# Stick-breaking attention from the farthest key block to the nearest, with the output multiplied by each block's total factor

### What does this kernel compute?

```python
z = jnp.einsum('bhtd,bhsd->bhts', q_blk, k_blk).astype(jnp.float32) * scale
strict = s_pos < t_pos
log_beta = jax.nn.log_sigmoid(z)
log_1m_beta = jnp.where(strict, jax.nn.log_sigmoid(-z), 0.0)
between = lax.cumsum(log_1m_beta, axis=3, reverse=True) - log_1m_beta
weights = jnp.where(strict, jnp.exp(log_beta + between), 0.0)
outs.append(jnp.einsum('bhts,bhsv->bhtv', weights.astype(v.dtype), v_blk))
```

### Which lines change?

Key blocks are walked from the farthest to the nearest. For each block TensorE makes, beside the triangle product, the block's total (minus ones, 64 columns for each head, into one bank for both). ScalarE's exponential turns it into a factor, GpSimd multiplies the output in SBUF by it, and VectorE adds the block's own output product, which now goes to a single bank in every step. The farthest block of a chunk is copied by VectorE instead. The running sums on GpSimd, the second pair of products on the logits' banks, and ScalarE's copies are gone. VectorE's last three additions stand behind the mean squares of two tiles that it makes for the next stage.

```diff
@@ -458,31 +458,36 @@
 
...
 
         SB_CHUNKS = [(pair, c) for pair in range(2) for c in range(2)]
-        STICK_BANKS, STICK_OUT = banks[0:6], banks[6:8]
...
+        STICK_BANKS, STICK_TOTALS, STICK_OUT = banks[0:6], banks[6], banks[7]
...
 
         def stick_bank(b, hh):
             return STICK_BANKS[(2 * b + hh) % len(STICK_BANKS)]
 
-        def stick_output(pair, c):
-
-            return O[:, 4 * c:4 * c + 4, SB0 + P * pair:SB0 + P * (pair + 1)]
+        def stick_output(pair, c, t0=0):
+
+            return O[:, 4 * c + t0 // P:4 * c + 4, SB0 + P * pair:SB0 + P * (pair + 1)]
+
+        def in_tiles(x):
+
+            return x.rearrange("p (i n) -> p i n", n=P)
 
         def sb_blocks(c):
 
 
-            n = 4 * c + 4
-            first = lambda j: max(0, (j - 4 * c) * P)
-            return [(n - 1 - j, j, first(j), first(j + 1)) for j in reversed(range(n))]
+            return [(j, max(0, (j - 4 * c) * P)) for j in range(4 * c + 4)]
+
+        def totals_before(b):
+
+            return sum(SB_STEPS[x][3] > 0 for x in range(b))
 
         SB_STEPS = [(x, *SB_CHUNKS[x], *block) for x in range(len(SB_CHUNKS)) for block in sb_blocks(SB_CHUNKS[x][1])]
 
@@ -1058,12 +1063,11 @@
             linear_over.append(4 * phases[0])
 
 
-            Q, K, V, L, W, R = sb_area()
+            Q, K, V, L, W, F = sb_area()
             weights("stick_qk")
-            sums = 0
             for b in range(len(SB_STEPS) + 2):
                 if b < len(SB_STEPS):
-                    x, pair, c, at, j, t0, above = SB_STEPS[b]
+                    x, pair, c, j, t0 = SB_STEPS[b]
                     for hh in range(2):
                         d = slice(64 * hh, 64 * hh + 64)
                         if b >= 3:
@@ -1072,31 +1076,30 @@
                                   Q[d, pair, c * HALF + t0:(c + 1) * HALF], start=True, stop=True, skip_group_check=True)\
                             .then_inc(stick_logits, 1)
                 if b >= 2:
-                    x, pair, c, at, j, t0, above = SB_STEPS[b - 2]
+                    x, pair, c, j, t0 = SB_STEPS[b - 2]
                     if b == 2:
                         pe.wait_ge(values_in, 16)
-                    if at == 0 and x >= 2:
-                        pe.wait_ge(stick_out_free, x - 1)
+                    else:
+                        pe.wait_ge(stick_added, b - 2)
                     pe.wait_ge(stick_exp, 2 * (b - 2) + 2)
                     for hh in range(2):
                         h = 2 * pair + hh
-                        ins = pe.matmul(STICK_OUT[x % 2][64 * hh:64 * hh + 64, t0:HALF], V[:, j, h * 64:h * 64 + 64],
-                                        W[b % 2][hh][:, t0:HALF], start=(at == 0), stop=True, skip_group_check=True)
-                    if j == 0:
-                        ins.then_inc(stick_out, 1)
+                        ins = pe.matmul(STICK_OUT[64 * hh:64 * hh + 64, t0:HALF], V[:, j, h * 64:h * 64 + 64],
+                                        W[b % 2][hh][:, t0:HALF], start=True, stop=True, skip_group_check=True)
+                    ins.then_inc(stick_out, 1)
                 if 1 <= b <= len(SB_STEPS):
-                    x, pair, c, at, j, t0, above = SB_STEPS[b - 1]
+                    x, pair, c, j, t0 = SB_STEPS[b - 1]
                     for hh in range(2):
-                        bank = stick_bank(b - 1, hh)
                         pe.wait_ge(stick_logs_done, 2 * (b - 1) + hh + 1)
-                        ins = pe.matmul(bank[:, t0:HALF], const("negtri"), L[(b - 1) % 3][hh][:, t0:HALF],
-                                        start=False, stop=True, skip_group_check=True)
-                        if at:
-                            sums += 1
-                            pe.wait_ge(stick_sums, sums)
-                            ins = pe.matmul(bank[:, above:HALF], const("negones"), R[at % 2][hh][:, above:HALF],
-                                            start=False, stop=True, skip_group_check=True)
-                        ins.then_inc(stick_weights, 1)
+                        pe.matmul(stick_bank(b - 1, hh)[:, t0:HALF], const("negtri"), L[(b - 1) % 3][hh][:, t0:HALF],
+                                  start=False, stop=True, skip_group_check=True).then_inc(stick_weights, 1)
+                    if j:
+                        if totals_before(b - 1):
+                            pe.wait_ge(stick_kept, totals_before(b - 1))
+                        for hh in range(2):
+                            ins = pe.matmul(STICK_TOTALS[64 * hh:64 * hh + 64, t0:HALF], const("negones")[:, 0:64],
+                                            L[(b - 1) % 3][hh][:, t0:HALF], start=True, stop=True, skip_group_check=True)
+                        ins.then_inc(stick_totals, 1)
             next_phase()
 
 
@@ -1824,35 +1827,31 @@
             linear("b")
             next_phase()
 
-            Q, K, V, L, W, R = sb_area()
+            Q, K, V, L, W, F = sb_area()
             act.preload_act_table_set("natural_log_exp_and_others")
-            for b in range(len(SB_STEPS) + 3):
+            for b in range(len(SB_STEPS) + 1):
                 if b < len(SB_STEPS):
-                    _, _, _, _, _, t0, _ = SB_STEPS[b]
+                    x, _, _, j, t0 = SB_STEPS[b]
                     for hh in range(2):
                         l = L[b % 3][hh][:, t0:HALF]
                         act.wait_ge(stick_abs, 2 * b + hh + 1)
                         do(l, l, ACT.Exp, scale=-1.0)
                         func(l, l, ACT.Ln, bias=1.0).then_inc(stick_logs, 1)
-                if 1 <= b <= len(SB_STEPS):
-                    _, _, _, _, _, t0, _ = SB_STEPS[b - 1]
+                if 1 <= b:
+                    _, _, _, j, t0 = SB_STEPS[b - 1]
                     for hh in range(2):
                         act.wait_ge(stick_weights, 2 * (b - 1) + hh + 1)
                         func(W[(b - 1) % 2][hh][:, t0:HALF], stick_bank(b - 1, hh)[:, t0:HALF], ACT.Exp).then_inc(stick_exp, 1)
-                if b >= 3:
-                    x, pair, c, _, j, _, _ = SB_STEPS[b - 3]
-                    if j == 0:
-                        if x == 0:
-                            for stored in stage_stored:
-                                act.wait_ge(stored, 16 * 14)
-                        if x == len(SB_CHUNKS) - 1:
-                            hear("dve")
-                            do(rstd[:, 0:16], rstd[:, 0:16], ACT.Ln)
-                            do(rstd[:, 0:16], rstd[:, 0:16], ACT.Exp, scale=-0.5)
-                            tell("dve")
-                        act.wait_ge(stick_out, x + 1)
-                        func(stick_output(pair, c), cut(STICK_OUT[x % 2], 4), ACT.Copy).then_inc(stick_out_free, 1)
-            act.wait_ge(stick_out_free, len(SB_CHUNKS))
+                    if j:
+                        n = totals_before(b - 1)
+                        act.wait_ge(stick_totals, n + 1)
+                        if n >= 2:
+                            act.wait_ge(stick_faded, n - 1)
+                        func(F[n % 2][:, t0:HALF], STICK_TOTALS[:, t0:HALF], ACT.Exp).then_inc(stick_kept, 1)
+            hear("dve")
+            do(rstd[:, 0:16], rstd[:, 0:16], ACT.Ln)
+            do(rstd[:, 0:16], rstd[:, 0:16], ACT.Exp, scale=-0.5)
+            tell("dve")
             next_phase()
 
 
@@ -2387,16 +2386,34 @@
             linear("b")
             next_phase()
 
-            Q, K, V, L, W, R = sb_area()
+            Q, K, V, L, W, F = sb_area()
             shut = const("shut")
-            for b, (_, _, c, at, j, t0, _) in enumerate(SB_STEPS):
+
+            def stick_added_up(b):
+
+                x, pair, c, j, t0 = SB_STEPS[b]
+                o = stick_output(pair, c, t0)
+                dve.wait_ge(stick_out, b + 1)
+                if j:
+                    dve.wait_ge(stick_faded, totals_before(b) + 1)
+                    dve.tensor_tensor(o, o, in_tiles(STICK_OUT[:, t0:HALF]), ALU.add).then_inc(stick_added, 1)
+                else:
+                    for stored in stage_stored if pair else ():
+                        dve.wait_ge(stored, 16 * 14)
+                    dve.tensor_copy(o, in_tiles(STICK_OUT)).then_inc(stick_added, 1)
+
+            for b, (_, _, c, j, t0) in enumerate(SB_STEPS):
                 for hh in range(2):
                     z, l = stick_bank(b, hh), L[b % 3][hh][:, t0:HALF]
                     dve.wait_ge(stick_logits, 2 * b + hh + 1)
                     if j >= 4 * c:
                         tt(z[:, t0:t0 + P], z[:, t0:t0 + P], shut, ALU.add)
+                    if b >= 3:
+                        dve.wait_ge(stick_totals, totals_before(b - 2))
                     dve.tensor_scalar(l.bitcast(U32), z[:, t0:HALF].bitcast(U32), 0x7FFFFFFF, None, ALU.bitwise_and)\
                         .then_inc(stick_abs, 1)
+                if b >= 3:
+                    stick_added_up(b - 3)
                 for hh in range(2):
                     z, l = stick_bank(b, hh), L[b % 3][hh][:, t0:HALF]
```

(47 more changed lines are left out.)

### Where does the old version spend its time?

One profiled execution on the slowest core, in us unless ns is written; L12 is line 12 of the kernel. 1 busy time (PEld: TensorE's weight loads), 2 busy tenths in 40 slices (PEclk: granted clock), 3 DMA queues, 4 the chain that ended last, 5 costly groups with the idle time before them and its releaser, 6 DMA issues.

```text
span 2122.0 us, 37952 instructions
## 1 busy us (share of the span) xinstructions
PE 2041.1 (96%) x15648; PEld 1164.8 (55%) x15648; DVE 914.3 (43%) x1510; ACT 572.8 (27%) x1046; POOL 319.9 (15%) x288
## 2 busy tenths in 40 slices
PE   7999999999999999998999999899899999999997
PEld 6466555765433445453446554465566666666653
DVE  2435553455555753586556553344611111111114
ACT  3123231423564221242122321143111111111213
POOL 0204333325231003004000010000100000000002
PEclk9999999999999999999999999999999999999999
DMA  9321131202404023600030301000899999999996
GB/s 356 112 80 36 54 115 29 96 26 85 130 0 149 30 87 69 168 1 1 0 119 11 119 1 43 20 31 40 322 383 402 413 406 411 410 404 410 400 365 248
DMA packets 109403, 349.00 MB, mean 164 GB/s; under 512 B 20264, under 2 KB 59584, under 8 KB 96256
## 3 DMA queue, kind: packets, MB, share of 16 engines
q1 hardware_dynamic: 65632, 280.23, 34.0%
q0 software_dynamic: 13312, 44.31, 6.4%
q10 hardware_dynamic: 30368, 23.23, 3.3%
HBM read 311.82 MB, written 41.29 MB: 166 GB/s over the span
## 4 chain that ended last, share of the span: by engine, by line
PE 86%; DVE 7%; ACT 4%; issue 1%; DMA 1%; POOL 1%; ACTq 0%; DVEq 0%; POOLq 0%; PEldq 0%
PE bank L693 19%; PE bank L1503 16%; PE bank L700 11%; PE bank L873 9%; PE bank L1519 8%; ACT work L1623 3%; PE bank L960 2%; PE bank L899 2%; PE bank L1296 1%; PE bank L1092 1%; PE bank L768 1%; PE bank L1509 1%; PE bank L1494 1%; DVE work L2139 1%; DVE O L2139 1%
## 5 line engine op out<-in xcount | busy, mean ns | idle before, releaser
L693 PE MATMUL bank<-slots,HT 128*128 128x512 f32 (+2 forms) x832 | 295.3, 511 | 1.7 <-DVEq L144 1.1
L1623 ACT ACTIVATE work<-bank 128x512 f32<-128x512 f32 (+6 forms) x225 | 117.0, 525 | 387.9 <-PE bank L693 102.8
L693 PEld LDWEIGHTS bank<-slots,HT 128*128 128x128 f32 x832 | 146.4, 190 | 134.0 <-issue 128.7
L1623 ACT ACTIVATE HT<-bank 64x256 f32<-64x256 f32 (+2 forms) x215 | 92.7, 431 | 428.7 <-PE bank L1503 279.1
L1623 ACT ACTIVATE work<-work 128x1024 f32<-128x1024 f32 (+7 forms) x199 | 158.6, 808 | 169.7 <-DVEq L144 114.6
L1503 PE MATMUL bank<-slots,HT 128*32 128x256 f32 x3136 | 173.0, 379 | 2.5 <-DVE HT L2887 1.3
L2893 DVE TENSOR_TENSOR HT<-HT,bank 64x256 f32<-64x256 f32 x97 | 41.1, 423 | 301.2 <-ACT HT L1623 301.2
L1503 PE MATMUL bank<-work,HT 128*32 128x256 f32 x3072 | 168.7, 379 | 0.0
L3007 POOL TENSOR_TENSOR work<-work 128x1024 f32<-128x1024 f32 (+4 forms) x80 | 120.3, 1503 | 241.2 <-DVEq L144 151.0
L1503 PEld LDWEIGHTS bank<-slots,HT 128*32 128x32 f32 x3136 | 105.4, 110 | 67.1 <-issue 3.7
L1503 PEld LDWEIGHTS bank<-work,HT 128*32 128x32 f32 x3072 | 101.1, 110 | 64.6
(11 more groups left out here) (317 smaller groups left out, 2953.7 us busy)
## 6 DMA issues: line engine op xcount, KB each, us to landing
slots<-in_w_e_gate_dram SPq DMA_DIRECT2D x17, 2048.0 KB
slots<-in_w_e_up_dram SPq DMA_DIRECT2D x17, 2048.0 KB, 15.8
slots<-in_w_e_down_dram SPq DMA_DIRECT2D x17, 2048.0 KB, 17.3
work<-in_w_e_gate_dram SPq DMA_DIRECT2D x16, 2048.0 KB, 11.0
work<-in_w_e_up_dram SPq DMA_DIRECT2D x16, 2048.0 KB, 15.7
work<-in_w_e_down_dram SPq DMA_DIRECT2D x16, 2048.0 KB
slots<-in_w_in_dram SPq DMA_DIRECT2D x9, 2048.0 KB, 8.5
slots<-in_w_ada_dram SPq DMA_DIRECT2D x6, 2048.0 KB, 13.4
```

Of the source, the lines that this page charges most:

```text
L693: ins = pe.matmul(bank, lhsT, rhs, start=(n == 0), stop=(n == len(pairs) - 1))
L1623: return act.activation(o, i, f, bias=bias, scale=scale, **more)
```

### How fast was the old version?

| | us |
|---|---|
| median of 3 runs | 2123.98 |
| smallest and largest | 2122.65 to 2125.26 |
| span of the profiled execution | 2122.0 |
| TensorE busy | 2041.1 (96%) |
| VectorE busy | 914.3 (43%) |
| ScalarE busy | 572.8 (27%) |
| GpSimd busy | 319.9 (15%) |

### What happened to the run time?

Change in run time: +2.4%.

The changed kernel took 2174.65 us (median of 4 runs, 2170.23 to 2178.08) against 2123.32 us before (4 runs, one more than in the table above): a ratio of 1.0241, 95% interval 1.0229 to 1.0254, some 51 us slower. The profiled execution spans 2168.4 us.

A forecast was written before the change was run, and what follows sets the result against it. TensorE was taken to bound the stick-breaking stage. From 2124 us, +33 for the steps' waits less saved work, +3 for the last additions and +4 for the clock gave 2164 us, range 2148 to 2192.

The forecast's parts named there:

- The wait that ends last: In a full stick-breaking step, output products wait for VectorE's addition behind two absolute values: 2.2 us new idle on TensorE.
- Less work on TensorE: In stick-breaking steps, running-sum products go and a 64-column pair comes: 0.7 us less in a full step.
- Waits less the work saved, and the tail: Net 1.4 us on average over 24 stick-breaking steps, +33 us; last three additions behind the next stage's mean squares, +3 us.
- The clock: In the stick-breaking stage, new steps busy for some 65% lower TensorE's clock: +4 us, with a long upper tail.
- The rival: In the stick-breaking steps, additions early enough that TensorE never waits: about 0.5 us a step less, near 2112 us; faster 0.04.

### Why was the prediction right, and where a term was off?

The main cause: TensorE issued the logits of a step and then had to wait, before the next output product, for an addition that VectorE does only after the two absolute values of those same logits. With a single output bank this wait came in 22 of 24 steps, 44.9 us in all; the gaps also let TensorE's clock fall. With the addition moved ahead of the absolute values, and nothing else, the kernel took 2127.1 instead of 2174.7 us.

Point by point:

- **The wait that ends last.** The prediction said that logits, two absolute values and an addition would stand in one line, and put the new idle at 2.2 us in a full step. In the changed kernel a full step has 1.97 us of it. With idle products of TensorE put into the gaps, so that the clock stays up, a step takes 7.04 us against 5.70: +1.34, forecast +1.4 to +1.5. In the kernel before, with its old work kept, a wait of the output products for the absolute values alone cost 41 us. This step held. It also agrees with the Trainium skill, "PSUM — Partial Sum Buffer", section "Engine vs sequencer instructions", by which VectorE's queue is strictly first in, first out. The trace agrees: in one full step of the changed kernel the output product that filled the bank had ended at 579.20 us (578.12 and 1.08), and VectorE emptied the bank only at 584.42, behind absolute values that started at 583.21, once their logits were there.
- **Less work on TensorE.** The prediction counted 0.7 us a full step as gained, and 0.5 us on average, 12 us in all. With the addition moved, a full step takes 4.99 us against 5.70, which is the 0.7 us. (The four products that fill the rest of the old step take 3.63 us, 0.91 each and not about 0.86 as the prediction has it; the difference did not matter.) Over the stage TensorE was then busy for 94.2 us against 103.5, at nearly the same clock (0.96 and 0.97): 9.4 us, a little less than counted.
- **Waits less the work saved, and the tail: +33 and +3 us.** Measured: idle +41.5 us (50.5 against 9.1), work -9.4 us, together +32.1 us with the tail in it. Forecast 36. From VectorE's last log factors to the end of the stage there were 10.8 us after and 8.6 before: +2.2 us for the tail.
- **The clock: +4 us. This term was mis-sized.** The changed kernel and the one with only the addition moved do the same products in the stage, and TensorE was busy for 113.6 and 94.2 us: 19.4 us for the low clock. Filling the gaps with idle products brought the clock from 0.85 back to 0.97 and the time down by 16.8 us, although it cannot shorten the waits; the stage's own products then took as long as with the addition moved (99.3 and 99.7 us, each kind of product added up, against 118.3 us in the changed kernel). The prediction judged by the share of busy time (some 65%) against two rows of the kernel before, and put into the upper tail of its range what was a regular cost. The clock went between its two levels again and again in the stage. A triangle pair of full width took 1.91 us from its start to the next product's at a granted clock of 1.00 (2.4 GHz) and 3.71 us at 0.50 (1.2 GHz), as these two windows of the changed kernel show (length; busy us and instructions of TensorE, weight loads, VectorE, ScalarE, GpSimd; granted clock):

```profile
579.13:581.04 1.91, 1.91 (x6) 0.68 (x4) 0.88 (x2) 1.23 (x2) 0.00 (x0) 1.00 0.00 0
571.10:574.81 3.71, 3.71 (x6) 1.18 (x4) 1.14 (x2) 1.47 (x3) 0.00 (x0) 0.50 0.00 0
```

"TensorE: Matmul & The Clock Gate" of the Trainium skill puts it, in "What's actually happening", so: the throttled clock is the default and activity releases it. The idle products, which compute nothing, agree: they gave 16.8 us.

The growth of the stage, 51.5 us, is so split into +41.5 idle, -9.4 work and +19.4 clock. The forecast of 2164 us stayed 11 us below the 2174.65: the clock term was 15 us too small and the rest 4 us too large, so a part of the one error was hidden by the other.

The rival, that the additions run early enough for TensorE not to wait, would have come to some 2112 us. With the addition moved it nearly does so, and yet the kernel took 2127.1 us, 0.16% more than before. TensorE's 9.4 us less work met 10.6 us more idle time in the stage (19.6 against 9.1). One wait of 5.6 us is for an addition behind the mean squares of the next stage's first tiles. At the start of the stage the first block is now 512 wide, so that the first two waits are 2.6 and 2.2 us instead of 1.3 and 0.7. At each of the three changes of chunk, the product of the last, 128 wide block waits another 1.7 to 2.2 us for an addition, which there stands behind the log factors of the new chunk's first, 512 wide block (5.6 us together). What the kernel would gain with the mean squares behind the additions was not tried.

### What carries over to other kernels?

Before you place a small new instruction on an engine that is not the bottleneck, write down what stands ahead of it in that engine's order, and whether that needs something the waiting engine issues just before its wait. Here the new work was small and its engine more than half idle, but its place closed a loop of TensorE, VectorE, TensorE in each step; moved ahead of two instructions it costs 0.16% in place of 2.4%. And where a change puts gaps into every step of TensorE, look for two costs: the idle time, and the products that then run at half clock. Here 41.5 us more idle time came with 19.4 us for the clock, with no single gap over 2.8 us.

### What did the runs show that I had not expected?

The clock does not follow the busy share in any simple way. In the changed kernel two stretches of 10 us:

```profile
610.00:620.00 10.00, 5.85 (x28) 2.18 (x26) 4.33 (x12) 4.94 (x13) 0.99 (x1) 1.00 0.00 0
620.00:630.00 10.00, 7.71 (x26) 3.18 (x26) 4.54 (x10) 4.63 (x12) 1.18 (x2) 0.69 0.00 0
```

The emptier one kept the full clock throughout. The next one had 0.69, and part of its higher busy time is the low clock itself, which makes each product longer. So a busy share alone, as the prediction used it, could not tell which steps would be slow.

The other thing is how cheap the cure for the clock was: 46 idle products of 512 columns in front of the waits made the changed kernel 16.8 us faster, not slower, since they ran in time that was lost anyway. They are no cure for the waits: that kernel is still 34 us behind the kernel before, and the one with the addition moved only 3 us.
